# Layer 1's attention: each head's softmax sums go by DMA into columns, one short reciprocal, and back by DMA

## The edit

For all heads but the last, the row of sums is moved by three DMAs that SyncE issues in `reciprocals(g)`. The first spreads one row of `raw` (1024 sums) over 128 partitions with 8 values each (`sums`); VectorE takes the reciprocal of those 8 columns at the start of step 1 (`recip`); the second DMA stores the result as a row in DRAM; the third reads that row into the 64 partitions of `rec`. `divide` moves from step 8 to step 6, ahead of that step's reads of maxima, and waits there for the third DMA. The last head keeps the eight reciprocals (`recip_last`). In SyncE's order each `reciprocals(g)` stands right behind a head's loads.

```diff
--- before.py
+++ after.py
@@ -1126,8 +1126,9 @@
         raw, rec, whole = sb("a1_raw", [128, LAT], F32), sb("a1_recip", [64, LAT], F32), sb("a1_whole", [128, LAT], F32)
         top, neg = sb("a1_top", [128, QT, 3], F32), sb("a1_negmax", [128, QT], F32R)
         ident = sb("a1_ident", [128, 128], F32R)
+        sums, cols = sb("a1_sums", [128, LAT // 128], F32), sb("a1_cols", [128, LAT // 128], F32)
         s = {x: sem("a1_" + x) for x in ("early", "unit", "zero", "qk0", "qk1", "v0", "v1", "rows", "aux", "auxr", "neg", "st", "exp", "pl",
-                                         "pv", "raw", "rec", "whole", "ohi", "out", "x")}
+                                         "pv", "raw", "sums", "cols", "row", "rec", "last", "whole", "ohi", "out", "x")}
         OB, XB = 4 * BANK, 6 * BANK
         KS, MAXES = TT, 20
         AUX = MAXES + 2
@@ -1176,13 +1177,26 @@
                                      S["v1"][x, :, :, bass.ds(h * VD1, VD1)].rearrange("t p v -> p t v"))\
                           .then_inc(s[f"v{par}"], 16)
 
+                def reciprocals(g):
+
+                    sp.wait_ge(s["raw"], g + 2)
+                    sp.dma_start(sums[:, :], raw[64:65, :].rearrange("o (p x) -> o p x", p=128)).then_inc(s["sums"], 16)
+                    sp.wait_ge(s["cols"], g + 1)
+                    sp.dma_start(S["sum"].rearrange("o (p x) -> (o p) x", p=128), cols[:, :]).then_inc(s["row"], 16)
+                    sp.wait_ge(s["row"], g * 16 + 16)
+                    sp.wait_ge(s["whole"], g + 1)
+                    sp.dma_start(rec[:, :], S["sum"].broadcast_to([64, LAT])).then_inc(s["rec"], 16)
+
                 load(0, 0, True)
                 load(1, 1, True)
                 for k in range(KT):
                     sp.dma_start(residual[:, k, :], S["h"][k, :, :]).then_inc(s["x"], 16)
                 with each(sp, HEADS1 // 2 - 1) as i:
                     load(i * 2 + 2, 0, False)
+                    reciprocals(i * 2)
                     load(i * 2 + 3, 1, False)
+                    reciprocals(i * 2 + 1)
+                reciprocals(HEADS1 - 2)
                 sp.wait_ge(s["st"], 2 * KS * HEADS1)
                 for N in range(RING):
                     load_block(e, sp, mixp, 0, N, w_out[N, :, :])
@@ -1300,9 +1314,10 @@
                         nc.vector.tensor_reduce(neg[:, :], top[:, :, :], AX.X, ALU.max, negate=True).then_inc(s["neg"], 1)
 
                 def step(h, par, tiles, kk, more):
-                    if tiles[1] is not None and kk < QT:
-                        recip(h - 1, kk)
-                    if tiles[1] is not None and kk == QT:
+                    if tiles[1] is not None and kk == 1:
+                        recip(h - 1)
+                    if tiles[1] is not None and kk == QT - 2:
+                        dve.wait_ge(s["rec"], h * 16)
                         divide(h - 1, 1 - par)
                     if more:
                         for u in UNITS.get(kk, ()):
@@ -1312,15 +1327,18 @@
                     if kk == QT + 1 and tiles[1] is not None:
                         low(h - 1, 1 - par, tiles[1])
 
-                def recip(g, x):
+                def recip(g):
+                    dve.wait_ge(s["sums"], g * 16 + 16)
+                    nc.vector.reciprocal(cols[:, :], sums[:, :]).then_inc(s["cols"], 1)
+
+                def recip_last(g, x):
 
                     if x == 0:
                         dve.wait_ge(s["raw"], g + 2)
                         dve.wait_ge(s["whole"], g + 1)
-                    nc.vector.reciprocal(rec[:, x * 128:(x + 1) * 128], raw[64:128, x * 128:(x + 1) * 128]).then_inc(s["rec"], 1)
+                    nc.vector.reciprocal(rec[:, x * 128:(x + 1) * 128], raw[64:128, x * 128:(x + 1) * 128]).then_inc(s["last"], 1)
 
                 def divide(g, par):
-                    dve.wait_ge(s["rec"], g * QT + QT)
                     dve.wait_ge(s["out"], g + 1)
                     nc.vector.tensor_tensor(whole[64 * par:64 * par + 64, :], raw[0:64, :], rec[:, :],
                                             ALU.mult).then_inc(s["whole"], 1)
@@ -1335,7 +1353,8 @@
                     read_aux(0, 0, u, True)
                 walk(dve, step)
                 for x in range(QT):
-                    recip(HEADS1 - 1, x)
+                    recip_last(HEADS1 - 1, x)
+                dve.wait_ge(s["last"], QT)
                 divide(HEADS1 - 1, 1)
                 low(HEADS1 - 1, 1, HEADS1 // 2 - 1)
                 dve.wait_ge(s["out"], HEADS1 + 1)
@@ -3227,7 +3246,7 @@
             ("q0", (HEADS0, 2, 128, T), F32), ("k0", (HEADS0, 2, 128, T), F32),
             ("v0", (HEADS0, 128, TT * VD0), F32), ("u0", (HEADS0, 128, T), F32),
             ("q1", (HEADS1 * 2, QK1, LAT), F32), ("k1", (HEADS1 * 2, QK1, T), F32),
-            ("v1", (2, TT, 128, HEADS1 * VD1), F32), ("h", (KT, 128, LAT), F32))}
+            ("sum", (1, LAT), F32), ("v1", (2, TT, 128, HEADS1 * VD1), F32), ("h", (KT, 128, LAT), F32))}
         e.ps = top.enter_context(nc.psum_tensor("ps", [128, 8 * BANK], F32))
         e.vec, e.ident, e.sel = sb("vec", [128, NVEC], F32), sb("ident", [128, 128], F32), sb("sel", [128, 130], F32)
         small = sb("small", [128, 8], F32)
```

## What the kernel has to compute

```python
MLA_HEADS = 16
MLA_QK = MLA_NOPE + MLA_ROPE      # 96
MLA_V = 64
...
def attn_core(q, k, v, scale):
    s = jnp.einsum('bqhd,bkhd->bhqk', q.astype(F32), k.astype(F32)) * scale
    p = jax.nn.softmax(s, axis=-1)
    return jnp.einsum('bhqk,bkhe->bqhe', p, v.astype(F32)).astype(v.dtype)
...
    o_l = sweep_query_blocks(lambda qi, kk, vv: attn_core(qi, kk, vv, scale), q_l, k_all, v_all)
    out_l = o_l.reshape(b, n, MLA_HEADS * MLA_V) @ w_out
```

## The kernel as it stood

| | before |
|---|---|
| median time (3 runs) | 3317.16 us |
| profiled execution, its own time | 3319.21 us |
| its span in the trace | 3317.4 us |
| PE busy | 3112.7 us (94%) |
| DVE busy | 1893.7 us (57%) |
| ACT busy | 1000.0 us (30%) |
| POOL busy | 1859.6 us (56%) |
| 2120 to 2260 us, inside the 16 heads: PE busy | 136.76 of 140 us |
| the same stretch: DVE, ACT, POOL busy | 100.47, 90.53, 108.33 us |
| the same stretch: granted clock, share of it | 1.00 |
| reciprocals of the heads (2000 to 2680 us) | 114.9 us in 126 recorded, mean 928 ns |

### Profiler output for the unedited kernel

One profiled execution on the slowest core, in us unless ns is written; L12 is line 12 of the kernel. 1 busy time (PEld: TensorE's weight loads), 2 busy tenths in 40 slices (PEclk: granted clock), 3 DMA queues, 4 the chain that ended last, 5 costly groups with the idle time before them and its releaser, 6 DMA issues. The chain is left out here.

```text
span 3317.4 us, 43848 instructions
## 1 busy us (share of the span) xinstructions
PE 3112.7 (94%) x14814; PEld 2557.1 (77%) x14814; DVE 1893.7 (57%) x2588; ACT 1000.0 (30%) x1747; POOL 1859.6 (56%) x1697
## 2 busy tenths in 40 slices
PE   7997998999999999999888879999998999999999
PEld 6776776788888888888776657777776778888887
DVE  5584665555444444444536756776766765445454
ACT  4322665140000000000334536666663321001110
POOL 3683765552222222222523247777777688888884
PEclk9998998999999999999999979999999999999999
DMA  6466223322222222212215863223223211111112
GB/s 231 125 191 192 66 56 119 121 66 69 63 63 63 63 63 63 63 63 63 83 34 165 253 202 85 58 63 83 58 58 121 70 57 45 57 51 57 45 50 82
DMA packets 160194, 297.27 MB, mean 90 GB/s; under 512 B 53344, under 2 KB 98144, under 8 KB 159968
## 3 DMA queue, kind: packets, MB, share of 16 engines
q1 hardware_dynamic: 148576, 254.08, 25.6%
q10 hardware_dynamic: 11520, 41.95, 4.3%
HBM read 233.06 MB, written 62.91 MB: 89 GB/s over the span
## 5 line engine op out<-in xcount | busy, mean ns | idle before, releaser
L1380 POOL TENSOR_TENSOR a_pl<-a_p,a_ph 128x512 fp32r<-128x512 f32 x320 | 430.1, 1365 | 140.1 <-ACT a_p L1354 140.0
L2308 DVE SCALAR_TENSOR_TENSOR residual<-ps,mod,residual 128x512 f32<-128x512 f32 (+1 forms) x440 | 302.8, 696 | 313.4 <-PE ps L164 313.4
L128 POOL TENSOR_TENSOR small<-ident 128x1 f32<-128x1 f32 x108 | 41.2, 381 | 705.9 <-PE ps L164 408.7
L164 PE MATMUL ps<-mixed_hi,l_whi 128*128 128x512 f32 (+1 forms) x1200 | 426.4, 355 | 6.0 <-PE ps L164 4.0
L164 PE MATMUL ps<-mixed_lo,l_whi 128*128 128x512 f32 (+1 forms) x1200 | 425.5, 355 | 0.0
L164 PE MATMUL ps<-mixed_hi,l_wlo 128*128 128x512 f32 (+1 forms) x1200 | 425.3, 354 | 0.0
L164 PE MATMUL ps<-hidden,l_whi 128*128 128x512 f32 (+1 forms) x1056 | 284.1, 357 | 6.3 <-POOL l_wlo L139 5.1
L164 PE MATMUL ps<-a_q,a_k 97*128 97x512 f32 x960 | 271.5, 398 | 1.0 <-DVE a_q L1289 1.0
L164 PEld LDWEIGHTS ps<-mixed_hi,l_whi 128*128 128x128 f32 x1200 | 227.3, 189 | 40.0 <-issue 8.1
L164 PEld LDWEIGHTS ps<-mixed_lo,l_whi 128*128 128x128 f32 x1200 | 227.3, 189 | 31.7
L164 PEld LDWEIGHTS ps<-mixed_hi,l_wlo 128*128 128x128 f32 x1200 | 227.1, 189 | 31.8
(11 more groups left out here) (342 smaller groups left out, 7446.8 us busy)
## 6 DMA issues: line engine op xcount, KB each, us to landing
l_raw<-in_w_ffn SPq DMA_DIRECT2D x66, 512.0 KB, 3.6
raw<-in_w_ffn SPq DMA_DIRECT2D x66, 512.0 KB, 3.7
l_vraw<-in_mod_t ACTq DMA_DIRECT2D x48, 512.0 KB, 3.7
a_k<-scratch_k SPq DMA_DIRECT2D x32, 480.0 KB, 6.2
f_vraw<-in_mod_t ACTq DMA_DIRECT2D x24, 512.0 KB, 4.1
a_q<-scratch_q SPq DMA_DIRECT2D x32, 384.0 KB, 5.0
a_k<-scratch_k SPq DMA_DIRECT2D x32, 320.0 KB, 7.8
a_v<-scratch_v SPq DMA_DIRECT2D x32, 320.0 KB, 5.1
```

The lines of the kernel that those rows point to most:

```text
L128: e.nc.gpsimd.tensor_tensor(e.spare[:, 0:1], e.ident[:, 0:1], e.ident[:, 0:1], ALU.mult)
L164: last = nc.tensor.matmul(out, a, b, start=at == 0, stop=at == n - 1)
L1380: nc.gpsimd.tensor_tensor(pl[:, kk % 2, c], p[:, kk % 2, c], ph[:, kk % 2, c].bitcast(F32), ALU.subtract).then_inc(s["pl"], 1)
L2308: last = nc.vector.scalar_tensor_tensor(h[:, m, a:a + w], e.ps[:, o:o + w], e.mod[:, g, c:c + 1], h[:, m, a:a + w], ALU.mult, ALU.add)
```

## On the chip

New time over old: 1.0101, so slower.

The changed kernel takes 3349.86 us (median of 4 runs, 3345.92 to 3354.89) against 3317.03 us before (4 runs); the ratio is 1.0101, with a 95% interval of 1.0085 to 1.0117. It is 33 us slower. The profiled execution took 3350.58 us, its span is 3348.8 us.

What follows compares the result with a forecast made beforehand. The prediction took TensorE to bound layer 1's attention. Likeliest, 17 us lost to the step 1 stall and 3 us kept from the earlier multiply made it 14 us slower: 3331 us, range 3310 to 3345.

Steps and rivals of the forecast that it cites:

- The main cause, and its place: At step 1, VectorE waits in order for the sums ahead of the maxima reads, stalling TensorE: 10 to 24 us.
- when the sums arrive: At step 1, the sums' DMA, queued behind two loads of values, was put as landing at 2143.4 to 2144.5.
- the stall: At TensorE's third product of the maxima: 0.7 to 1.7 us in each of 14 heads, likeliest 17 us lost.
- a gain "kept" of 3 us: Multiply at step 6: up to 10 us to win, part lost to the keys' load wait, likeliest 3 us kept.
- the prize of multiplying two steps earlier: Product at step 6 instead of 8: TensorE's 11.4 us in 31 waits expected to go, up to 10 us won.
- this wait in one head (0.53 us): First product of the maxima already waits 0.53 us for the keys' load, so part of the gain is not kept.
- The relief of VectorE: Eight reciprocals of about 0.88 us each taken away: not time in themselves, since VectorE has room.

## Afterwards

### Why the prediction was wrong

**The main cause, and its place, were right.** The forecast said that nothing is won by relieving VectorE, that VectorE's in-order wait for the row of sums at step 1 would stop its reads of maxima, that TensorE would stall at its third such product, and that this would outweigh the earlier multiply. The kernel went from 3317 to 3350 us. With VectorE's wait moved from step 1 to step 3 and every DMA kept, it took 3323.2 us; with the sums' DMA issued ahead of the values' loads and the wait kept at step 1, 3325.7 us. Either edit alone takes away 24 to 27 of the 33 us. The main cause of the loss is the pair: a small DMA put behind 640 KB of loads on one queue, and an engine that waits for it in order, ahead of work that TensorE needs.

**Mis-sized: when the sums arrive.** The forecast put the sums at 4.7 to 5.8 us after the copy out of PSUM ends, and the stall at 0.7 to 1.7 us a head, with 17 us in all as the likeliest. The reciprocal began 6.3 us after the copy's end in a typical head (5.7 to 6.9 in 14 heads), and the stall is 1.74 us a head, 24 us in 14 heads, at the top of what was forecast for it; moving the wait to step 3 gave back 26.7 us. Left out was the issue itself. SyncE was still issuing the values' loads when the copy was done (0.2 to 1.2 us lost), and then took 3.1 us (median) to issue the sums' DMA. The early multiply has a part in it, for it brings the copy and the values' loads 1.1 us nearer to the loads of queries and keys on the same queue: with the reciprocal at step 3 in both, the sums' issue took 2.8 us (median) with the multiply at step 6 and 2.1 with it at step 8. In the one head with no loads ahead of it the same DMA was issued in 0.49 us and landed in 3.2 us:

```profile
2521.47 0.49 SPq L1183 DMA_DIRECT2D a_sums<-a_raw  x1
...
2524.69 0.20 DVE L1332 RECIPROCAL a_cols<-a_sums 128x8 f32<-128x8 f32 x1 [6.47 <-DMA a_sums<-a_raw]
```

In all 14 heads with loads ahead the reciprocal began 2.3 to 3.0 us after the end of that issue, and in this one 2.7 us after it. So here what the loads cost falls before the issue is done. With the sums' DMA ahead of the values' loads, and only the loads of queries and keys ahead of it, the issue took 0.5 us and the landing another 3.4 us (median, 2.4 to 4.5), so those loads cost something too. The length of such a row is that of the issue and not of the transfer: the Trainium skill says in Perfetto Trace Analysis, under DMA Instruction — HWDGE (DVE, Sync), that it covers a wait for the descriptor generator, the making of the descriptors and the issuer's own semaphore updates, and that the movement of the data is not in the profile. This trace agrees, since the sums land 2.7 us after the end of a row of 0.49 us. Why the issue is long behind the loads (2.2 to 4.0 us) no run here shows.

**The step that failed: a gain "kept" of 3 us was a loss of 7.** The forecast took TensorE's 11.4 us of waits for GpSimd as the prize of multiplying two steps earlier, expected it to go, and expected 3 us of it to be kept. The waits did go (to 1.7 us), and the copy came 1.1 us earlier in each head (4.53 instead of 5.64 us after the issue of the head's first load). But the first product of the maxima waits for all four loads of queries and keys, whose arrival is tied to their issue. It started 9.15 us after that issue, against 9.25 before: the wait for the keys rose from 1.4 to 17.2 us and took back all but 0.1 of the 1.1 us. The forecast had seen this wait in one head (0.53 us) and allowed for it in part only. What nobody had charged is the other side: at step 6 the multiply holds up the reads of maxima, and TensorE waits 0.3 us (its weight load 0.7 us) once a head. With the reciprocal at step 3 throughout, the kernel took 3323.2 us with the multiply at step 6 and 3315.8 us with it at step 8. That is 7.4 us lost, where 3 us gained was forecast. The two misses are about equal, some 10 us each (a stall of 26.7 us for 17, and 7.4 lost for 3 gained), and together they carry the result over the range's upper end of 3345 us.

**The gain is there, behind the keys.** With the reciprocal at step 3, the multiply at step 6, and the first product waiting for the high parts alone, the kernel took 3296.0 us; the same split of the wait on the kernel before gave 3305.9 us (on two chips, on which the kernel before took 3316.5 and 3316.7 us). The 9.9 us between them are what columns and early multiply bring together when TensorE does not wait for the keys.

**The relief of VectorE was rightly put at nothing.** With the reciprocal at step 3 and the multiply at its old step 8, VectorE is busy 1791.3 us instead of 1893.7, and the kernel took 3315.8 us against 3316.5: no difference.

**Still open.** The waits for GpSimd that the early multiply removed were put down to ScalarE's late exponentials. At step 8 the multiply also makes a pair of GpSimd's subtractions 1 us longer (below). No run tells which of the two TensorE waited for.

### What to carry to other kernels

Before a small DMA is put on a queue, look at what is issued there just ahead of it, and charge both the wait until the issuer is free and an issue that is itself slow behind large loads; put the small one first if its reader stands in the way of others. A wait in an in-order engine belongs behind the work that the bottleneck needs and not ahead of it. And before counting a removed wait as won, measure from the event that starts the next load (here the issue of a head's first load) to the instruction that needs it: if that distance equals the load's time, removing a stall between them gives nothing.

### What the runs showed of the hardware

A transfer of 4 KB is not one price. Spreading one row over 128 partitions landed 3.2 us after its issue with nothing ahead; the store of the same 4 KB from 128 partitions to a row in DRAM landed after 1.4 us, in every one of 15 times, and the spread of that row to 64 partitions (256 KB) after 3.4 us.

The multiply (64x1024, both operands in SBUF) and GpSimd's subtractions stretch each other, and which of them grows more goes by where the multiply falls. With the reciprocal at step 3, the multiply at step 6 (first pair of lines) and at step 8 (second pair), as start, duration, engine:

```profile
2126.15 2.54 POOL L1399 TENSOR_TENSOR a_pl<-a_p,a_ph 128x512 fp32r<-128x512 f32 x2 [0.93 <-ACT a_p L1373]
...
2127.72 2.05 DVE L1343 TENSOR_TENSOR a_whole<-a_raw,a_recip 64x1024 f32<-64x1024 f32 x1
...
2131.20 3.52 POOL L1399 TENSOR_TENSOR a_pl<-a_p,a_ph 128x512 fp32r<-128x512 f32 x2 [0.94 <-ACT a_p L1373]
...
2132.07 1.51 DVE L1343 TENSOR_TENSOR a_whole<-a_raw,a_recip 64x1024 f32<-64x1024 f32 x1
```

At step 6 the multiply begins during the second subtraction of a pair and ends 1.08 us after that pair (2129.77 against 2128.69), within 0.01 us in each of 14 heads, whether it lasts 2.05 or 2.16 us; the pair keeps its 2.54 us. At step 8 it begins during the first, takes 1.51 us, and the pair takes 3.52 us and ends 1.14 to 1.16 us after the multiply, again in each of 14. At the end of the last head the same multiply took 1.22 us in both kernels. The rows read as if the two took turns; no run with one of them alone was made.

Short stalls of TensorE can cost more than themselves. In the kernel with the sums ahead of the values, TensorE waited 1.90 us for the keys at one head, and then ran for a few microseconds at the lower clock. Its windows (us, busy us of each engine with counts, granted clock, share of DMA, GB/s):

```profile
2165.00:2182.00 17.00, 15.10 (x71) 11.56 (x72) 5.79 (x10) 11.48 (x21) 14.08 (x11) 1.00 0.61 135
2183.00:2186.00 3.00, 3.00 (x8) 2.19 (x7) 1.33 (x2) 0.68 (x2) 1.27 (x1) 0.51 0.24 86
```

A granted clock of 0.51 is the lower level, 1.2 of 2.4 GHz; products follow one another after 0.43 us there and after 0.23 us before it. The fourth product of the maxima came 5.14 us after the first instead of 3.58, 1.56 us more, in 4 of the 13 heads after the first. Not every such wait does it: in the kernel with the reciprocal at step 3 a wait of 1.86 us was followed by the usual 3.59 us. What decides it no run here shows. With the wait for the keys split no head showed it, and the granted clock was 1.00 from 2000 to 2480 us, with TensorE busy 476.16 of 480 us.
